# Cached attention pages: the GpSimd queue's share of the loads goes to the scalar engine's queue

## The chip, the cores and the metric

The kernel runs on one core of a Trainium2 chip. The metric is the device time of one execution in microseconds; lower is better. Before the change the median of 3 runs is 4224.7 us (4219.03 to 4230.78).

## What is computed

Two layers of a decoder trunk for 512 prompt tokens and 8 sampled sequences of 4 new tokens each, with the same weights. A layer is half a feed-forward, a mixer with three branches (A: gated chunks, B: forgetting attention, C: matrix memory), a gated merge, and half a feed-forward. The part that matters here is branch B of the sampled sequences: each attends to 1024 cached positions, which lie in 8 pages of 128 rows per sequence, found through a page table.

```python
def fox_sample(q, k_new, v_new, lf_new, k_pages, v_pages, lf_pages):
    k = jnp.concatenate([k_pages.reshape(Bd, past, H_B, DH_B), k_new], axis=1)
    v = jnp.concatenate([v_pages.reshape(Bd, past, H_B, DH_B), v_new], axis=1)
    ...
    F = jnp.cumsum(lf, axis=1)
    out = fox_block(q, k, v, F[:, past:], F, kpos[past:], kpos)   # softmax(q k / 8 + F_t - F_s) v
```

Per layer 64 pages of keys and 64 of values are read, each 128 x 512 float32, 256 KB.

## The kernel before

The program is written out engine by engine: each engine has a list of instructions of its own, and semaphores order them across engines. TensorE is the busiest. Weights come through two slots `W[0]`, `W[1]`, which SyncE (SP) fills in the order of use (`load`, L442).

The cached pages are handled in quads. A quad is one page of each of 4 sequences; a layer has 32 quads: 0 to 7 the keys of sequences 0 to 3, 8 to 15 the keys of sequences 4 to 7, 16 to 31 the values in the same two groups. `PLACES` holds three quads in SBUF; quad n goes to place n % 3, so it may be loaded once quad n - 3 is used. TensorE says so with the semaphore `s_quad`, one count per used quad, and both loading queues wait until it has reached n - 2. Quad 2's place is shared with the prompt's attention, so quad 2 waits for the last of 32 maxima there (`s_max`). Each quad's loads are split over two queues: SP loads the first `share(n)` pages (2, or 3 in every fourth quad) and the GpSimd queue (POOL) the rest (2, or 1). `load_quad` reads the page number from the table into a register of the issuing engine (L417) and starts the transfer (L418). SP runs its list between two weight loads of the merge, POOL right after its loads of the cached forget values (L521), which it issues before the prompt's attention begins.

TensorE's side: prompt attention; then, for each of two groups, scores of the new keys (tile `q`), 8 quads of keys into PSUM (tile `g`), and four more matmuls that add the forget values; then for each group transposes of the probabilities (L559, tile `tb`) and 8 quads of values. Before each quad, `quad_in` waits for the pages of both queues.

ScalarE's side at that point: the last copy of the prompt's attention (L1188), one exponential per group (L1195, L1197), and per group two copies of turned probabilities (L1201, L1204). Its list holds no page load. The stores of results go through its queue (`store`, L958).

Of the kernel before, what the change touches and what calls it, by code (L numbers as in the profile page):

```python
# [35 lines left out]
PAGES, PAGE = 8, 128  # L36
# [111 lines left out]
def build(nc, d, out):  # L148
    ctx = ExitStack()
    with ctx:  # L150
# [9 lines left out]
        def sem(name):  # L160
            return ctx.enter_context(nc.semaphore(name))
# [184 lines left out]
        s_max = sem("fox_max")  # L346
# [5 lines left out]
        s_lf = sem("past_logf_in")  # L352
        s_lff = sem("past_logf_used")
        s_pgs = [sem(f"pages_in{i}_by_sp") for i in range(3)]
        s_pgp = [sem(f"pages_in{i}_by_pool") for i in range(3)]
        s_quad = sem("quads_used")
        s_lfs = sem("past_logf_summed")
        s_qs = sem("queries_spread")
# [12 lines left out]
        s_outa = sem("outputs_out_act")  # L371
# [30 lines left out]
        QUADS = 4 * PAGES  # L402

        def quad(n):

            return ("cache_k", "cache_v")[n // (2 * PAGES)], n // PAGES % 2, n % PAGES

        def share(n):

            return 3 if n % 4 == 3 else 2  # L410

        def load_quad(eng, l, n, mine, landed):

            cache, g, pg = quad(n)
            for s in mine:
                at = (4 * g + s) * PAGES + pg
                r = eng.value_load(TABLE[0:1, at:at + 1], min_val=0, max_val=POOL - 1)  # L417
                eng.dma_start(PLACES[n % 3][s], d[cache][bass.ds(l * POOL + r, 1)].rearrange("a p n -> (a p) n"))\  # L418
                    .then_inc(landed, 16)
# [68 lines left out]
        @block.gpsimd  # L488
        def _(po):
            po.wait_ge(s_in, 16)  # L490
            small_free = Tally(s_smallf)
            lf_free = Tally(s_lff)
            c0f = Tally(s_c0f)
            for l in range(L):

                small_free.n += 1
                po.wait_ge(s_smallf, small_free.value())
                for dst, name in ((BADA[:], "b_ada"), (GN[:], "g_norm"), (GVA[:], "g_va"), (BS[:], "b_s"),
                                  (WST[:], "w_s"), (WSS[:], "w_s_new"), (BROWS[:], "b_rows"), (GQK[:], "g_qk"),
                                  (WFI[:], "w_rows"), (M0[:], "m0"), (N0[:], "n0")):  # L500
                    src = d[name][bass.ds(l, 1)]
                    if name == "g_va":
                        src = src.rearrange("a n -> (a n)")[None, :].to_broadcast([P, 512])
                    elif name == "b_s":
                        src = src.rearrange("a g n -> (a g) n")[None, :, :].to_broadcast([P, 4, P])
                    elif len(src.shape) == 3:
                        src = src.rearrange("a p n -> (a p) n")
                    else:
                        src = src.rearrange("a p g n -> (a p) g n")
                    po.dma_start(dst, src).then_inc(s_small, 16)  # L510

                c0f.n += 1
                po.wait_ge(s_c0f, c0f.value())
                po.dma_start(CS, d["C0"][bass.ds(l, 1)].rearrange("a p h s v -> (a p) h s v")).then_inc(s_c0, 16)
                lf_free.n += 1
                po.wait_ge(s_lff, lf_free.value())
                for s in range(SEQS):
                    for pg in range(PAGES):
                        at = s * PAGES + pg
                        r = po.value_load(TABLE[0:1, at:at + 1], min_val=0, max_val=POOL - 1)  # L520
                        po.dma_start(LFC[HB * s:HB * s + HB, pg * PAGE:(pg + 1) * PAGE],  # L521
                                     d["cache_f"][bass.ds(l * POOL + r, 1)].rearrange("a h n -> (a h) n"))\
                            .then_inc(s_lf, 16)
                po.wait_ge(s_outa, 16 * (11 * l + 8))
                for n in range(QUADS):
                    if n == 2:
                        po.wait_ge(s_max, 32 * (l + 1))
                    po.wait_ge(s_quad, QUADS * l + max(n - 2, 0))
                    load_quad(po, l, n, range(share(n), 4), s_pgp[n % 3])


        @block.tensor
        def _(pe):
# [11 lines left out]
                                               pvm=s_pvm, m=s_m).items()}  # L545
            c0 = Tally(s_c0, 16)
            pin_sp = [Tally(s, 16) for s in s_pgs]
            pin_po = [Tally(s, 16) for s in s_pgp]
            step = [0]

            def wait(tally, n=1):
                tally.n += n
                pe.wait_ge(tally.sem, tally.value())
# [14 lines left out]
            def weights():  # L568
                s = step[0] % 2
                step[0] += 1  # L570
                wait(w_in[s])
                return s
# [72 lines left out]
            for _ in range(L):  # L645
# [89 lines left out]
                for h in range(HC):  # L735
                    for j in range(TILES):
                        n = h * TILES + j
# [107 lines left out]

                def quad_in(n):
                    wait(pin_sp[n % 3], share(n))
                    wait(pin_po[n % 3], 4 - share(n))

                wait(t["qs"])  # L850
                wait(t["lfs"])
                for g in range(2):
                    wait(t["ln"])
                    for s in range(4):
                        r = slice(32 * s, 32 * s + 32)
                        for hp in range(4):
                            mm(Q[r, g, 0:NS], QS[:, hp, 4 * g + s, :, :], QKB[:, 4 + hp, NP:T], hp == 0, False)
                    mm(Q[:, g, 0:NS], past_sel[:, g, :], LFE[0:64, :], False, False)
                    mm(Q[:, g, 0:NS], DIAG[0:NS, g, :], seq01, False, False)
                    mm(Q[:, g, 0:NS], ident, new_mask[:, g, :], False, True).then_inc(s_ss, 1)  # L860
                    p = unit()
                    for pg in range(PAGES):
                        n = g * PAGES + pg
                        quad_in(n)
                        for hp in range(4):
                            for s in range(4):
                                last = mm(G[32 * s:32 * s + 32, 2 * p + pg // 4, pg % 4 * P:(pg % 4 + 1) * P],
                                          QS[:, hp, 4 * g + s, :, :], PLACES[n % 3][s][:, hp * P:(hp + 1) * P],
                                          pg % 4 == 0 and hp == 0, False)
                        last.then_inc(s_quad, 1)  # L870
                    for a in range(2):
                        last = mm(G[:, 2 * p + a, :], past_sel[:, g, :], LFC[0:64, a * 512:(a + 1) * 512], False, True)
                    last.then_inc(s_unit, 1)
                for g in range(2):
# [6 lines left out]
                    for pg in range(PAGES):  # L881
                        n = (2 + g) * PAGES + pg
# [18 lines left out]
                for _ in range(KD):  # L901
                    s = weights()
                    for b in range(3):
                        product(unit(), [W[s][:, (k * 3 + b) * P:(k * 3 + b + 1) * P] for k in range(KD)], hk)
                    s = weights()
# [5 lines left out]
                for _ in range(OUT_STEPS // 2):  # L911
                    for _ in range(2):
                        s = weights()
# [8 lines left out]
        def _(ac):  # L922
# [12 lines left out]
            def wait(tally, n=1):  # L935
                tally.n += n
                ac.wait_ge(tally.sem, tally.value())
# [7 lines left out]
            def mine():  # L945
                p = un.take()
                ac.wait_ge(s_unit, un.u.value())
                return p
# [4 lines left out]
            def drained(ins, p):  # L953
                ins.then_inc(s_dr[p], 1)
# [76 lines left out]
            for l in range(L):  # L1031
# [73 lines left out]
                for h in range(HC):  # L1105
# [8 lines left out]
                    for j in range(TILES):  # L1114
                        n = h * TILES + j
# [50 lines left out]
                for hp in range(4):  # L1166
# [6 lines left out]
                    for n in range(8):  # L1173
                        it, i = hp * 8 + n, n % TILES
# [13 lines left out]
                    drained(ac.activation(YB[:, hp, 0:NP], G[:, 2 * p, :], ACT.Copy), p)  # L1188
                wait(t["p"], 32)

                for g in range(2):
                    p = mine()
                    wait(t["smx"])
                    nm, s1, s2 = (SMALL[:, c:c + 1] for c in (26 + 6 * g, 27 + 6 * g, 28 + 6 * g))
                    drained(ac.activation(SSC[g][:, 0:PAST].rearrange("p (a n) -> p a n", a=2),  # L1195
                                          G[:, 2 * p:2 * p + 2, :], ACT.Exp, bias=nm, accum_out=s1), p)
                    ac.activation(SSC[g][:, PAST:PAST + NS], Q[:, g, 0:NS], ACT.Exp, bias=nm, accum_out=s2)\  # L1197
                        .then_inc(s_sex, 1)
                for g in range(2):
                    wait(t["pst"])  # L1200
                    ac.activation(PT[g][:, 0:8, :].rearrange("p (a b) n -> p a (b n)", a=2), TB[:, :, :],  # L1201
                                  ACT.Copy).then_inc(s_ptk, 1)
                    wait(t["pst"])
                    ac.activation(PT[g][0:NS, 8, :], Q[0:NS, g, 0:P], ACT.Copy).then_inc(s_ptk, 1)  # L1204
                un.take(2)

                ac.wait_ge(s_outa, outs.value())
# [539 lines left out]
```

## Time and profile before

| | us |
|---|---|
| median of 3 runs (lowest, highest) | 4224.7 (4219.03, 4230.78) |
| the profiled execution | 4219.62 |
| its span, first to last instruction | 4218.0 |
| TensorE matmul busy | 3710.1 (88%) |
| ScalarE busy | 820.2 (19%) |
| GpSimd busy | 137.4 (3%) |

The busy time of POOL holds its DMA instructions; SP and ScalarE issue theirs from the sequencer, which isn't counted as busy. The span falls into stages with different limits, and the pages are read in two of them, at about 1241 to 1362 us (layer 0) and 3332 to 3456 us (layer 1).

### The profile page before, as it was taken

What the parts mean: (1) busy time and instruction counts of PE and PEld (TensorE: products, weight loads), DVE (VectorE), ACT (ScalarE), POOL (GpSimd) and SP (SyncE); (2) the same over time, 40 slices, a digit from 0 to 9 for tenths busy, and PEclk for the clock granted to TensorE, in tenths of its full rate; (3) what the DMA queues carried; (4) which work ended last, traced back from release to release, by engine and by line L of the source; (5) the groups of instructions that cost most, each with busy time, mean ns of one, the idle gap of its engine ahead of it and who ended that gap; (6) DMA issues with size and microseconds to landing.
All of it is one profiled execution on the core that took longest, in us unless ns stands there. A gap on an engine that the chain in (4) does not pass through costs nothing.

```text
span 4218.0 us, 49519 instructions
## 1 busy us (share of the span) xinstructions
PE 3710.1 (88%) x21398; PEld 2990.1 (71%) x21398; DVE 1219.9 (29%) x1892; ACT 820.2 (19%) x1075; POOL 137.4 (3%) x268
## 2 busy tenths in 40 slices
PE   5799999878777999899967999998777769999999
PEld 2499985545443888899935999854544438879999
DVE  4533330141310111433355333302332101114333
ACT  4421211211220000221154212112012100012221
POOL 0000000002002000000000000000120010000000
PEclk8799999869555999999988999997685569999999
DMA  7422121102017112222264221111020252221221
GB/s 274 170 95 86 73 78 71 40 12 75 11 54 246 68 68 93 80 81 89 82 242 157 76 103 72 66 67 40 13 76 10 96 204 76 75 88 63 98 81 72
DMA packets 62572, 381.66 MB, mean 90 GB/s; under 512 B 11298, under 2 KB 12674, under 8 KB 42514
## 3 DMA queue, kind: packets, MB, share of 16 engines
q1 hardware_dynamic: 44930, 337.40, 21.5%
q0 software_dynamic: 14400, 34.09, 2.4%
q10 hardware_dynamic: 3024, 7.00, 0.4%
q8 instruction: 169, 2.77, 0.3%
q14 instruction: 49, 0.40, 0.0%
HBM read 369.21 MB, written 9.23 MB: 90 GB/s over the span
## 4 chain that ended last, share of the span: by engine, by line
PE 79%; DVE 10%; DMA 5%; ACT 3%; issue 1%; SPq 1%; POOL 0%; ACTq 0%; DVEq 0%; POOLq 0%
PE g L556 73%; PE q L556 5%; DMA w<-in_w_ada 3%; DVE ada_w_lo L1371 2%; ACT ada_w_hi L1037 1%; DVE area L1557 1%; PE tb L559 1%; DMA area<-in_cache_k 1%; DMA area<-in_cache_v 1%; DVE area L1584 1%; DVE area L1488 1%; SPq L417 1%; DVE area L1270 1%; DVE area L1594 1%; DVE area L1262 1%
## 5 line engine op out<-in xcount | busy, mean ns | idle before, releaser
L556 PE MATMUL g<-h,w 128*128 128x272 f32 x2816 | 667.3, 399 | 16.0 <-DVE h L1276 14.9
L556 PEld LDWEIGHTS g<-h,w 128*128 128x128 f32 x2816 | 543.8, 194 | 135.9 <-issue 16.1
L556 PE MATMUL g<-h_hi,w_hi 128*128 128x272 f32 x2816 | 596.0, 294 | 47.2 <-DVE h_lo L1282 47.2
L556 PE MATMUL g<-h_hi,w_lo 128*128 128x272 f32 x2816 | 591.1, 292 | 0.0
L556 PE MATMUL g<-h_lo,w_hi 128*128 128x272 f32 x2816 | 590.5, 291 | 0.0
L981 ACT ACTIVATE w_hi<-w 128x1024 fp32r<-128x1024 f32 (+2 forms) x240 | 274.6, 1146 | 1199.3 <-PE g L556 1199.3
L556 PEld LDWEIGHTS g<-h_hi,w_hi 128*128 128x128 f32 x2816 | 450.3, 192 | 56.5 <-issue 35.2
L556 PEld LDWEIGHTS g<-h_hi,w_lo 128*128 128x128 f32 x2816 | 450.7, 191 | 0.0
L556 PEld LDWEIGHTS g<-h_lo,w_hi 128*128 128x128 f32 x2816 | 450.2, 192 | 0.0
L1295 DVE TENSOR_TENSOR w_lo<-w,w_hi 128x1024 fp32r<-128x1024 f32 (+2 forms) x240 | 319.3, 1332 | 366.5 <-ACT w_hi L981 363.2
L556 PE MATMUL g<-area,w 128*128 128x272 f32 x1280 | 296.4, 393 | 3.8 <-DVE area L1641 3.8
L556 PE MATMUL g<-acts_hi,w_lo 128*128 128x272 f32 x1408 | 291.4, 288 | 0.0
L556 PE MATMUL g<-acts_hi,w_hi 128*128 128x272 f32 x1408 | 291.1, 288 | 0.0
L556 PE MATMUL g<-acts_lo,w_hi 128*128 128x272 f32 x1408 | 290.3, 288 | 0.0
L556 PEld LDWEIGHTS g<-area,w 128*128 128x128 f32 x1280 | 243.0, 190 | 54.6 <-issue 4.6
L556 PE MATMUL g<-ada_w_hi,cond_hi_lo 128*18 128x512 f32 x288 | 133.9, 465 | 111.7 <-DVE ada_w_lo L1371 111.4
L556 PE MATMUL q<-area 128*32 128x512 f32 (+4 forms) x496 | 182.6, 861 | 44.9 <-DMA area<-in_cache_v 38.5
L556 PEld LDWEIGHTS g<-acts_hi,w_hi 128*128 128x128 f32 x1408 | 221.3, 188 | 0.0
L556 PEld LDWEIGHTS g<-acts_lo,w_hi 128*128 128x128 f32 x1408 | 221.2, 189 | 0.0
L556 PEld LDWEIGHTS g<-acts_hi,w_lo 128*128 128x128 f32 x1408 | 219.8, 189 | 0.0
L556 PE MATMUL g<-w,h 128*128 128x512 f32 (+1 forms) x480 | 207.7, 592 | 0.0
L556 PE MATMUL g<-area 128*64 128x128 f32 (+2 forms) x480 | 141.7, 486 | 58.7 <-DVE area L1481 30.5
(214 smaller groups left out, 2840.4 us busy)
## 6 DMA issues: line engine op xcount, KB each, us to landing
w<-in_w_up SPq DMA_DIRECT2D x44, 2048.0 KB, 7.4
w<-in_w_ada SPq DMA_DIRECT2D x36, 2048.0 KB, 7.5
w<-in_w_in SPq DMA_DIRECT2D x16, 2048.0 KB, 7.5
w<-in_w_down SPq DMA_DIRECT2D x16, 1536.0 KB, 6.6
w<-in_w_gate SPq DMA_DIRECT2D x16, 1536.0 KB, 6.7
w<-in_w_down SPq DMA_DIRECT2D x16, 1280.0 KB, 5.5
area<-in_cache_k SPq DMA_DIRECT2D x72, 256.0 KB, 4.5
area<-in_cache_v SPq DMA_DIRECT2D x72, 256.0 KB, 4.4
```

The costliest lines, as they stand in the source:

```text
L417: r = eng.value_load(TABLE[0:1, at:at + 1], min_val=0, max_val=POOL - 1)
L556: return pe.matmul(o, a, b, start=start, stop=stop, skip_group_check=True, **kw)
L559: return pe.transpose(o, a, idn)
L981: ac.activation(WH[i % 2][:, 0:n], W[slot][:, o:o + n], ACT.Copy).then_inc(s_wh, 1)
L1037: ac.activation(WHA[s][:], W[s][:], ACT.Copy).then_inc(s_wh, 1)
L1262: drained(ve.reciprocal(RS, RS), p)
L1270: link(ve.tensor_tensor(o, X[:, k, :], RS, ALU.mult))
L1295: ve.tensor_tensor(WL[i % 2][:, 0:n], W[(base + step) % 2][:, o:o + n], WH[i % 2][:, 0:n], ALU.subtract).then_inc(s_wl, 1)
L1371: ve.tensor_tensor(WLA[j][:], W[j][:], WHA[j][:], ALU.subtract).then_inc(s_wl, 1)
L1488: link(ve.reciprocal(d_, d_))
L1557: drained(ve.reciprocal(RT[:, m % 2, :], RT[:, m % 2, :]), p)
L1584: link(ve.tensor_tensor_reduce(SCR[:, it % 2, 0:w], Q[:, it % 2, 0:w], NF[:, h % 4, 0:w], 1.0, -BIG, ALU.add, ALU.max, SMALL[:, 18 + it % ...
```

## The change

POOL's list of page loads is taken out, and ScalarE's list gets it. There, the loads stand between ScalarE's own steps of the sampled attention: `pages(n)` issues the loads of all quads below n that have not been issued. Up to quad 9 they come before the first exponential, up to 17 before the second, up to 25 before the second group's copies, and the rest after these. The waits on `s_outa`, `s_max` and `s_quad` are the same as POOL's were. The semaphores that count the landed pages are renamed, and TensorE waits for those.

```diff
@@ block.gpsimd
-                po.wait_ge(s_outa, 16 * (11 * l + 8))
-                for n in range(QUADS):
-                    if n == 2:
-                        po.wait_ge(s_max, 32 * (l + 1))
-                    po.wait_ge(s_quad, QUADS * l + max(n - 2, 0))
-                    load_quad(po, l, n, range(share(n), 4), s_pgp[n % 3])
@@ block.tensor
-                    wait(pin_po[n % 3], 4 - share(n))
+                    wait(pin_ac[n % 3], 4 - share(n))
@@ block.scalar
                 wait(t["p"], 32)
+                loaded = [0]
+                def pages(upto):
+                    for n in range(loaded[0], upto):
+                        if n == 2:
+                            ac.wait_ge(s_max, 32 * (l + 1))
+                        ac.wait_ge(s_quad, QUADS * l + max(n - 2, 0))
+                        load_quad(ac, l, n, range(share(n), 4), s_pga[n % 3])
+                    loaded[0] = upto
+                ac.wait_ge(s_outa, 16 * (11 * l + 8))
                 for g in range(2):
+                    pages((g + 1) * PAGES + 2)
                     p = mine()
                     wait(t["smx"])
...
                 for g in range(2):
+                    pages((g + 2) * PAGES + 2 if g else 2 * PAGES + 2)
                     wait(t["pst"])
...
+                pages(QUADS)
                 un.take(2)
```

## Rows read from the trace of the kernel before

**Rows 1.** The page's head, and the chain that ended last, shares by engine

```profile
span 4218.0 us, 49519 instructions
...
PE 79%; DVE 10%; DMA 5%; ACT 3%; issue 1%; SPq 1%; POOL 0%; ACTq 0%; DVEq 0%; POOLq 0%
```

**Rows 2.** Who waited for the page loads (L418): us in all, times

```profile
  PE g L556: 41.0, 17
  PE q L556: 38.5, 17
```

**Rows 3.** Windows: stretch, length, busy us per engine (instructions), clock, DMA share, GB/s

```profile
1245.00:1250.50 5.50, 5.40 (x142) 4.79 (x140) 0.00 (x0) 0.60 (x1) 0.54 (x1) 1.00 0.15 48
1250.50:1274.50 24.00, 13.33 (x165) 8.21 (x165) 0.00 (x0) 0.00 (x0) 6.97 (x13) 0.59 0.95 318
...
1247.50:1361.90 114.40, 74.36 (x723) 33.99 (x722) 4.27 (x11) 5.16 (x12) 26.82 (x50) 0.58 0.78 267
```

**Rows 4.** The chain that ended last, behind quad 0: start, us, what

```profile
1248.71 0.27 SPq L417
...
1249.42 0.33 SPq L418
...
1249.80 0.27 SPq L417
...
1253.79 5.98 DMA area<-in_cache_k
```

**Rows 5.** Timeline of TensorE: start, us, instructions, [idle before <- what ended it]

```profile
1247.57 2.83 PE L556 MATMUL g<-area,qs 128*32 128x128 f32 x96
...
1277.45 5.02 PE L556 MATMUL g<-area,qs 128*32 128x128 f32 x96
1287.39 1.93 PE L556 MATMUL g<-area,qs 128*32 128x128 f32 x32 [4.93 <-DMA area<-in_cache_k]
...
3338.86 2.83 PE L556 MATMUL g<-area,qs 128*32 128x128 f32 x96
```

**Rows 6.** Timeline of POOL: its first page load, and its page of quad 3

```profile
1012.27 0.57 POOL L418 DMA_DIRECT2D area<-in_cache_k  x1 [0.74 <-issue]
...
1249.88 0.54 POOL L418 DMA_DIRECT2D area<-in_cache_k  x1 [6.78 <-PE g L556]
```

**Rows 7.** Timeline of ScalarE: the last copy before the stage, the first exponential

```profile
1245.84 0.60 ACT L1188 ACTIVATE area<-g 128x512 f32<-128x512 f32 x1 [1.41 <-PE g L556]
1276.22 1.11 ACT L1195 ACTIVATE area<-g,area 128x1024 f32<-128x1024 f32 x1 [29.78 <-DVE area L1609]
...
3337.14 0.60 ACT L1188 ACTIVATE area<-g 128x512 f32<-128x512 f32 x1 [2.43 <-PE g L556]
```

**Rows 8.** Landing of pages: POOL's first four, then SP's one at 1249.4

```profile
DMA to landing us min/median/max: 2.7/3.0/3.3
...
DMA to landing us min/median/max: 2.7/2.7/2.7
```

**Rows 9.** Queue instructions of the page loads, 1240 to 1362: ns min/median/max

```profile
L417 SPq TENSOR_LOAD <-table x68: 263/269/288, 1240.2 to 1353.9; - x68
L417 POOLq TENSOR_LOAD <-table x52: 282/290/303, 1240.3 to 1351.7; - x52
...
L418 SPq DMA_DIRECT2D area<-in_cache_k x32: 332/333/341, 1241.0 to 1295.1; - x32
```

**Rows 10.** SP's first register loads and issue of the layer, and ScalarE's stores beside

```profile
L417 SPq TENSOR_LOAD <-table x4: 464/836/1527, 1032.0 to 1037.6; - x4
...
L418 SPq DMA_DIRECT2D area<-in_cache_k x1: 352/352/352, 1033.0 to 1033.0; - x1
...
L958 ACTq DMA_DIRECT2D out_v<-area x2: 392/459/526, 1032.2 to 1032.6; - x2
```

**Rows 11.** Who waited for POOL's page loads alone: us in all, times

```profile
  PE g L556: 6.8, 4
  PE q L556: 4.8, 4
```

More of the change, by code:

```diff
@@ L354, in build @@
         s_pgs = [sem(f"pages_in{i}_by_sp") for i in range(3)]
-        s_pgp = [sem(f"pages_in{i}_by_pool") for i in range(3)]
+        s_pga = [sem(f"pages_in{i}_by_act") for i in range(3)]
         s_quad = sem("quads_used")
@@ L547, in _ @@
             pin_sp = [Tally(s, 16) for s in s_pgs]
-            pin_po = [Tally(s, 16) for s in s_pgp]
+            pin_ac = [Tally(s, 16) for s in s_pga]
             step = [0]
```

## The prediction

> **What bounds the kernel now.** The page comes first: nearly all of the chain that ended last is matmul, and the page transfers show up only at the level of a per cent [rows 1]. So the change can only be worth something inside the two stretches, one a layer, in which cached pages are read. The view of the page loads with their waiters says how much TensorE waits there: 41.0 + 38.5 = 79.5 us in 34 waits over both layers [rows 2]. The windows show what limits such a stretch. Between quad 2 and the end of the first eight quads the 16 DMA engines are 0.95 busy at 318 GB/s; in the 5.5 us ahead of it they are 0.15 busy, because TensorE is still on quads that were loaded earlier; the whole stage of layer 0 lasts 114.4 us [rows 3]. The chain shows the order: when quad 0 is used, SP takes a register load and a DMA issue for each page, the first issue 0.71 us after the release (1248.71 to 1249.42), one page each 1.09 us (1248.71 to 1249.80), and quad 4's last page needs 5.98 us to land in the crowd [rows 4]. TensorE's timeline shows the result: three quads in one go (x96 records, 2.83 us from 1247.57, 0.94 each), then idleness until the pages of the next ones land; after quad 10, used in a run of 5.02 us that starts at 1277.45, it waits 4.93 us for quad 11 [rows 5].
>
> **What the change moves.** Two pages of each quad, one of every fourth: 56 of 128 a layer. What they load and where stays; queue and order differ. On POOL the first four (quads 0 and 1) start at 1012.27, some 235 us ahead of use, and cost nothing [rows 6]. ScalarE reaches the same loads only after its last work on the prompt's attention, the copy at L1188, which starts at 1245.84 (3337.14 in layer 1), 1.73 and 1.72 us before TensorE begins quad 0 (1247.57 and 3338.86) [rows 5, 7].
>
> *Start of the stage.* If ScalarE's queue is free when that copy starts, and one of its pages costs what one of SP's costs, the two pages of quad 0 are issued at 1245.84 + 0.71 = 1246.55 and at 1247.64. A page alone lands in 2.7 us, on POOL's queue as on SP's [rows 8], and the engines are nearly idle here [rows 3]. Quad 0 is complete at 1247.64 + 2.7 = 1250.34 instead of ready at 1247.57: **2.8 us later**. No row shows a page load on ScalarE. Below, the cost is 0: the queue may run ahead of the copy's wait, and then the pages land in time. Above: the copy must end first (0.60), the first register load is slow as SP's first was in a batch (0.464 against 0.269 us, 0.2 more) [rows 9, 10], the landing takes 5.98 instead of 2.7 (3.3 more) and quad 0 runs at the lower clock, 1.93 instead of 0.94 us (1.0 more): 7.9. I take 2.8, since the idle engines and the lone landing are the nearest rows. Quads 1 and 2 then come 2.2 us apart (two pages each); that is hidden, because SP needs 3 × 1.09 us for quad 3 after quad 0 and asks for quad 2's release only after quad 4, 5.5 us on.
>
> *More traffic in the stage.* Four pages that were loaded long before now fall into it. At 318 GB/s a page of 262 kB takes 0.82 us. ScalarE issues its six first pages from 1246.55 to 1252.0; SP's first page of quad 3 follows at 1250.34 + 0.94 + 0.73 = 1252.0. Five of the six go into idle engines, one falls into the crowd: **0.8 us** (0 to 1.6).
>
> *The pages behind ScalarE's own work.* Quads 10, 18 and 26 are asked for only behind an exponential or the copies of turned probabilities. For quad 10 the exponential starts at 1276.22 [rows 7]: 1276.22 + 0.71 + 1.09 + 2.7 = 1280.7, and TensorE needs it at 1277.45 + 5.02 × 2/3 = 1280.8 (both shift alike). If the queue comes free only when the four instructions there end, 1.47 us later, it is 1.4 late. I cost it at nothing: the 4.93 us wait for quad 11, whose SP pages start at quad 8's release, covers it [rows 5]. Without that cover it is 1.4 us at three places in two layers, 8.6 in all (0 at the low end).
>
> *What is queued behind the new waits.* The page of quad 9 waits for quad 6, that of quad 17 for quad 14, that of quad 25 for quad 22; the exponentials and copies behind them need quad 7, 15 and 23 and more. So ScalarE's compute is not held up: nothing. The sigmoids of the merge need TensorE's work of after the stage: nothing. POOL's next loads are those of the following layer: nothing.
>
> *Reaction.* POOL starts its DMA for quad 3 at 1249.88, 1.17 us after the release that SP answers in 0.71 [rows 4, 6]. ScalarE, by SP's rows, is 0.46 us earlier. Only 8 of the 34 waits were ended by POOL's pages (11.6 us) [rows 11]: a gain of 0 to 3.7. I take 0, since DMA engines at 0.95 leave an earlier request to queue.
> The Trainium skill, "DMA: Bandwidth & Descriptors", section "Specifications", gives a first byte after about 1 us on the GpSimd path and 0.6 us on that of SP and ScalarE. By it each moved page would land 0.4 us sooner, an estimate of 3.2 us gained at those 8 waits, which would make 4.0 of the 7.2 below; the lone landings here, 2.7 us on either queue [rows 8], do not show it.
>
> The sum: 2.8 + 0.8 = 3.6 us a layer, 7.2 in all (0 to 19). The profiled execution took 4219.62 us (span 4218.0), so 4226.8 for it; it lies 5.1 below the median of the runs shown, 4224.7, so the median becomes **4231.9, or 4232**. That is +0.17%, and about 0.3% (12.7 us) is what a measurement of this kernel can tell from no change.
>
> **Rivals.**
> (a) *SP's register loads become slow* beside an active ScalarE queue: the slower case. At 1032 to 1038, while ScalarE's stores of v were in flight, SP's register loads took 0.464 to 1.527 us, median 0.836, against 0.269 in the stage [rows 9, 10]. Eight SP pages stand on the path of each eight quads (five for quads 3 and 4, three for quad 7), 64 over both layers: 64 × 0.57 = 36 us, 4268. It decides from 0.09 us a load on (64 × 0.09 + 7.2 = 13). Against: those were stores that read SBUF, with a weight load beside them; POOL's page loads, which also write SBUF, did nothing of the kind.
> (b) *Issues of the two queues exclude each other.* SP's issue at 1033 overlaps one of ScalarE's and takes 0.352 instead of 0.333 [rows 9, 10]; at worst each of the 64 waits out a whole issue: 64 × 0.33 = 21 us, 4253. The overlapping row speaks for 64 × 0.019 = 1.2.
> The Trainium skill, "Perfetto Trace Analysis", section "DMA Instruction — HWDGE (DVE, Sync)", describes a descriptor generator that sequencers share and lock for exclusive use, which speaks against this change; the row agrees that there is a price, not that it is large.
> (c) *The cover of quads 10, 18 and 26 is gone*: 7.2 + 8.6 = 15.8, 4240.5.
> (d) *The quicker reaction counts*: at all 34 waits, 34 × 0.46 = 15.6 less; with the late start 8.4 less, 4216; without it, 4209. Against: 26 of the waits are SP's.
>
> **How the numbers follow.** The forecast 0.60; (a) 0.06; (b) 0.08; (c) 0.12; (d) 0.14, of which 0.04 without a late start. Slower by over 0.3% are (a), (b), (c) and the 0.06 of the forecast that lies near its upper bounds: 0.32. Faster is 0.04. The rest is 0.64. The range reaches down to 4218, 2 us short of (d) at its full price with the late start, and up to 4247, (c) and the 6 us by which single runs differ from their median; it leaves out (a), (b) and the fast end of (d), 0.18.
>
> **What would show it.** Right: TensorE's first run of K quads breaks up; quad 0 starts near 1250.3, quads 1 and 2 some 2.2 us apart, quad 3 near 1260, and the stage is some 3 to 4 us longer in each layer, with SP's register loads still at 0.27 and its issues at 0.33. Wrong: a quad 0 still at 1247.6 (the queue ran ahead), register loads or issues of SP that grew, quads 11, 19 or 27 late by more than the start, or waits on pages that shrank in sum.

## The result and the profile after

The changed kernel takes 4231.82 us (median of 20 runs, 4220.05 to 4240.35). The kernel before, run beside it, takes 4220.01 (20 runs, 4213.25 to 4230.78). The ratio is 1.0025 with an interval of 1.0017 to 1.0033, which is 10.6 us more (7.2 to 13.9; the two medians lie 11.8 apart): a small loss, and within the 0.3% that the prediction called no change. The change does what its diff says. On the page GpSimd's queue (q0) falls from 34.09 to 4.72 MB and ScalarE's (q10) rises from 7.00 to 36.37, the 112 pages of 262 kB; the chain by engine is that of before [rows 1] but for a per cent between DMA and ScalarE. The rows below are the two queues on the page of before, then the head, the queues and the chain on the page of after.

```profile
q0 software_dynamic: 14400, 34.09, 2.4%
q10 hardware_dynamic: 3024, 7.00, 0.4%
```

```profile
span 4235.3 us, 49521 instructions
...
q10 hardware_dynamic: 19152, 36.37, 2.5%
q0 software_dynamic: 5440, 4.72, 0.4%
...
PE 79%; DVE 10%; DMA 6%; ACT 2%; issue 1%; SPq 1%; ACTq 0%; POOL 0%; DVEq 0%; POOLq 0%
```

The profiled execution (span 4235.3) lies above the median; the comparison of times goes by the runs and only durations of single steps by this trace. In the code of after, TensorE's matmuls have line 550, the last copy before the stage line 1182 and the page loads still lines 417 and 418.

The first view to read is the chain that ended last, at the start of the stage in layer 0 (start, us, what). It answers to [rows 7] for the copy and [rows 4] for the issues:

```profile
1244.25 0.04 ACT area L1182
1244.34 0.48 ACTq L417
1245.25 0.36 ACTq L418
1245.64 0.30 ACTq L417
1246.34 2.97 DMA area<-in_cache_k
1249.31 0.14 issue
1249.45 1.69 PE g L550 x32
1251.16 0.27 SPq L417
```

The way from the last copy to the first quad is now one unbroken chain through ScalarE's queue: the copy starts, 0.09 us later the sequencer takes the register load (three semaphore waits that are already fulfilled lie between), the first page is issued at 1245.25, the second at 1246.34, it lands 2.97 us later, and TensorE begins quad 0 at 1249.45. That is 1249.45 − 1244.25 = 5.20 us behind the start of the copy. In before it was 1247.57 − 1245.84 = 1.73 [rows 5, 7].

TensorE's timeline (start, us, instructions, idle time before and what ended it) shows the same from the other side. Quads 0 to 3 of layer 0, then quads 10, 11 and 26, the first small product behind the last quad, quad 0 of layer 1 and its small product:

```profile
1249.45 1.67 PE L550 MATMUL g<-area,qs 128*32 128x128 f32 x32 [3.40 <-DMA area<-in_cache_k]
1251.76 1.76 PE L550 MATMUL g<-area,qs 128*32 128x128 f32 x32 [0.63 <-DMA area<-in_cache_k]
1253.93 1.08 PE L550 MATMUL g<-area,qs 128*32 128x128 f32 x32 [0.42 <-DMA area<-in_cache_k]
1258.26 1.93 PE L550 MATMUL g<-area,qs 128*32 128x128 f32 x32 [3.24 <-DMA area<-in_cache_k]
...
1283.43 1.29 PE L550 MATMUL g<-area,qs 128*32 128x128 f32 x32 [0.19 <-DMA area<-in_cache_k]
1290.16 1.94 PE L550 MATMUL g<-area,qs 128*32 128x128 f32 x32 [5.44 <-DMA area<-in_cache_k]
...
1345.67 1.06 PE L550 MATMUL q<-area 128*32 128x512 f32 x8 [0.37 <-DMA area<-in_cache_v]
...
1367.90 3.60 PE L550 MATMUL g<-cst,area 128*128 128x16 f32 x16
...
3354.28 1.94 PE L550 MATMUL g<-area,qs 128*32 128x128 f32 x32 [3.35 <-DMA area<-in_cache_k]
...
3470.98 3.60 PE L550 MATMUL g<-cst,area 128*128 128x16 f32 x16
```

The run of 96 matmul records of before [rows 5] has broken into three quads that each wait for a page, 3.40 us for the first. Layer 1 does the same: the copy there starts at 3349.13 (row below), quad 0 at 3354.28, 5.15 us later instead of 1.72. ScalarE's timeline has the copies:

```profile
1244.25 0.60 ACT L1182 ACTIVATE area<-g 128x512 f32<-128x512 f32 x1 [1.50 <-PE g L550]
...
3349.13 0.60 ACT L1182 ACTIVATE area<-g 128x512 f32<-128x512 f32 x1 [2.58 <-PE g L550]
```

So the start of the stage is (5.20 − 1.73) + (5.15 − 1.72) = 3.47 + 3.43 = 6.9 us later over both layers. The engines' windows put a number on the idle time. The first row is the time from 0.84 us ahead of the copy to 0.54 us ahead of quad 0, the second the crowd behind it, the third from quad 0 to the small products (columns as in [rows 3]):

```profile
1243.41:1248.91 5.50, 2.64 (x46) 2.23 (x44) 0.00 (x0) 0.60 (x1) 0.00 (x0) 1.00 0.32 100
...
1253.00:1276.60 23.60, 14.88 (x212) 9.17 (x203) 0.00 (x0) 0.00 (x0) 0.00 (x0) 0.57 1.00 328
...
1249.45:1367.90 118.45, 72.35 (x720) 33.64 (x721) 4.27 (x11) 5.16 (x12) 0.00 (x0) 0.60 0.81 265
```

In the first stretch TensorE works 2.64 of 5.50 us, against 5.40 in that of before [rows 3]. In the crowd the DMA engines are 1.00 busy at 328 GB/s, against 0.95 at 318.

The instructions of the queues, 1240 to 1370 us (ns min/median/max), answer to [rows 9]; the two rows at the end are the page loads at 1256 us alone:

```profile
L417 SPq TENSOR_LOAD <-table x66: 264/269/281, 1251.2 to 1358.5; - x66
L417 ACTq TENSOR_LOAD <-table x56: 277/287/482, 1244.3 to 1356.3; - x56
...
L418 SPq DMA_DIRECT2D area<-in_cache_k x31: 332/333/763, 1240.4 to 1298.1; - x31
...
L418 ACTq DMA_DIRECT2D area<-in_cache_k x28: 344/350/640, 1245.2 to 1295.9; - x28
...
L418 SPq DMA_DIRECT2D area<-in_cache_k x1: 763/763/763, 1256.2 to 1256.2; - x1
...
L418 ACTq DMA_DIRECT2D area<-in_cache_k x1: 640/640/640, 1256.4 to 1256.4; - x1
```

SP's register loads take what they took, 269 ns, and its issues 333 ns with two exceptions (763 and 571). ScalarE's take 287 and 350 ns, some 18 ns more each.

### The profile page after: what moved, and what is told of

The parts are those of the page before. It is cut to its first block, busy times and chain, and to the rows that moved or that the text cites. A ratio compares the mean times of both kernels' runs of the same rounds, so it can differ in the third digit from the quotient of the medians.

```text
span 4235.3 us, 49521 instructions
## 1 busy us (share of the span) xinstructions
PE 3719.4 (88%) x21398; PEld 2994.7 (71%) x21398; DVE 1220.0 (29%) x1892; ACT 819.9 (19%) x1075; POOL 77.3 (2%) x156
## 3 DMA queue, kind: packets, MB, share of 16 engines
q10 hardware_dynamic: 19152, 36.37, 2.5%
q0 software_dynamic: 5440, 4.72, 0.4%
## 4 chain that ended last, share of the span: by engine, by line
PE 79%; DVE 10%; DMA 6%; ACT 2%; issue 1%; SPq 1%; ACTq 0%; POOL 0%; DVEq 0%; POOLq 0%
PE g L550 73%; PE q L550 5%; DMA w<-in_w_ada 3%; DVE ada_w_lo L1380 2%; ACT ada_w_hi L1031 1%; DVE area L1566 1%; PE tb L553 1%; DMA area<-in_cache_k 1%; DMA area<-in_cache_v 1%; DVE area L1593 1%; DVE area L1497 1%; SPq L417 1%; DVE area L1279 1%; DVE area L1603 1%; DVE area L1271 1%
```

## The experiments

Three theories stood against each other. All three contain the late start that the rows above show, some 7 us in both layers; they differ on the other 5 of the 12 us by which the medians differ. *A, the late start alone*: ScalarE reaches the pages of quads 0 and 1 only behind the prompt's attention, so that quad 0 waits for them and four more pages fall into the stage. *B, the bytes*: besides the start, the pages hold the DMA engines longer on the hardware queue than on GpSimd's, whenever they are issued. *C, the order*: besides the start, the loads of quads 10, 18 and 26, which stand behind ScalarE's exponentials and copies, come too late.

**GpSimd's queue, made late.** The kernel before, in which GpSimd starts its page loads only when ScalarE has passed the wait of its last copy. No page moves to another queue. A expects 9 to 12 us more than before, B and C the 7 of the start.

```diff
                 po.wait_ge(s_outa, 16 * (11 * l + 8))
+                po.wait_ge(s_late, l + 1)
                 for n in range(QUADS):
...
                 wait(t["p"], 32)
+                ac.sem_inc(s_late, 1)
```

> The kernel before, with one wait more: GpSimd's queue starts its page loads only when ScalarE's queue has passed its last copy of the prompt's attention, the point at which the changed kernel starts them. Everything stays on GpSimd's queue. The changed kernel is 12 us slower than the one before; its trace shows 3.4 us of that at quad 0 in each layer and 2.6 more a layer, on average, later in the stage. Theory A (the late start and the pages that it puts into the busy stage are all of it): 3.4 to 3.7 at quad 0 and 0.8 to 2.6 behind it, so 9 to 12 us slower than before. Theory B (a start of 3.4 a layer, and the rest because the pages move in smaller packets on ScalarE's queue, at 3.04 instead of 2.92 us of DMA time a MB): 7 us slower, DMA time a MB as before. Theory C (a start of 3.4 a layer, and the rest because quads 10, 18 and 26 are loaded behind ScalarE's own steps): 7 us slower.

Measured: 4229.11 us (11 runs, 4222.13 to 4231.88), ratio to before 1.0020 (1.0011 to 1.0029): 8.4 us more (4.6 to 12.2). TensorE's timeline at quads 0 to 2:

```profile
1248.93 1.94 PE L558 MATMUL g<-area,qs 128*32 128x128 f32 x32 [3.95 <-DMA area<-in_cache_k]
1251.43 1.93 PE L558 MATMUL g<-area,qs 128*32 128x128 f32 x32 [0.56 <-DMA area<-in_cache_k]
1253.63 1.08 PE L558 MATMUL g<-area,qs 128*32 128x128 f32 x32 [0.27 <-DMA area<-in_cache_k]
```

The copy starts at 1243.18 here, so quad 0 is 5.75 us behind it (5.69 in layer 1): 4.0 us a layer later than in before, 8.0 in all, of 8.4 measured. The queue of before, made late, loses about as much as the change does, so the late start costs without any move of pages. Between A's 9 to 12 and the 7 of B and C the interval doesn't decide. The version also prices GpSimd's slower answer: its first issue comes 1244.47 − 1243.18 = 1.29 us behind the copy's start (POOL's timeline, row below), ScalarE's in the changed kernel 1.00 us behind it.

```profile
1244.47 0.57 POOL L419 DMA_DIRECT2D area<-in_cache_k  x1 [238.49 <-issue]
```

**ScalarE's queue, made early.** The changed kernel, with the loads of quads 0 and 1 issued ahead of the projection of the prompt's queries, behind a wait that stands there anyway; all other loads where the change has them. A expects the time of before, B and C 5 us more.

```diff
                 ac.wait_ge(s_outa, outs.value())
+                loaded = [0]
+                def pages(upto):
...
+                pages(2)
                 each(8, lambda i, p: ac.activation(halves(QKB[:, i, :]), both(p), ACT.Copy))
```

> The changed kernel, with quads 0 and 1 issued by ScalarE's queue where it waits for its stores, ahead of the projection of the queries, as early as GpSimd did. Quad 0 should start right behind the scores again, as in the kernel before. Theory A: as fast as before, within 2 us. Theory B: 5 us slower than before, in the stage, with 3.03 us of DMA time a MB instead of 2.92. Theory C: 5 us slower than before, with quads 10, 18 and 26 or the quads behind them later, and the DMA time a MB not decisive.

Measured: 4223.99 us (11 runs, 4220.27 to 4225.16), ratio 1.0005 (0.9996 to 1.0013): between 1.7 less and 5.5 more than before. The interval lies wholly below that of the change, so the early start takes back most of the loss; the 5 us of B and C lie inside it, near its end. ScalarE's timeline shows the four loads issued some 306 us ahead of the last copy (start, us):

```profile
939.84 3.55 ACTq L418 DMA_DIRECT2D area<-in_cache_k  x4
...
1246.03 0.60 ACT L1194 ACTIVATE area<-g 128x512 f32<-128x512 f32 x1 [1.39 <-PE g L550]
```

and TensorE's timeline two quads in one go, 1247.76 − 1246.03 = 1.73 us behind the copy as in before; only quad 2 now waits:

```profile
1247.76 1.95 PE L550 MATMUL g<-area,qs 128*32 128x128 f32 x64
...
1252.61 1.08 PE L550 MATMUL g<-area,qs 128*32 128x128 f32 x32 [2.89 <-DMA area<-in_cache_k]
```

**The order of quads 10, 18 and 26.** The changed kernel with these three quads issued ahead of ScalarE's exponentials and copies instead of behind them; the start stays late.

```diff
-                    pages((g + 1) * PAGES + 2)
+                    pages((g + 1) * PAGES + 3)
...
-                    pages((g + 2) * PAGES + 2 if g else 2 * PAGES + 2)
+                    pages((g + 2) * PAGES + 3 if g else 2 * PAGES + 3)
```

> The changed kernel, with quads 10, 18 and 26 issued ahead of ScalarE's exponential or copies instead of behind them; the start is late as in the changed kernel. Theories A and B: as the changed kernel, 11 to 12 us slower than before. Theory C: 7 us slower than before, all of it at quad 0.

Measured: 4230.67 us (12 runs, 4218.83 to 4237.07), ratio 1.0020 (1.0011 to 1.0029), 8.4 us more than before (4.6 to 12.2): not told apart from the change, but C's 7 us lie in the interval as well as A's 11 to 12. That the order is the whole loss is excluded, since then nothing would be left; a gain of a few us from it would not show in intervals of this width. What speaks against C is the trace of after, where the three quads hardly wait (below). The start is late as in after, 1253.46 − 1248.54 = 4.92 us behind the copy in TensorE's timeline:

```profile
1253.46 1.41 PE L550 MATMUL g<-area,qs 128*32 128x128 f32 x32 [3.12 <-DMA area<-in_cache_k]
```

**Both.** The early loads and the other order together.

> Both edits: quads 0 and 1 issued early by ScalarE's queue, and quads 10, 18 and 26 ahead of ScalarE's own steps. The order of the page loads is then that of the kernel before; only the queue differs. Theories A and C: as fast as before, within 2 us. Theory B: 5 us slower than before.

Measured: 4221.74 us (11 runs, 4216.82 to 4228.9), ratio 1.0000 (0.9992 to 1.0009): between 3.4 less and 3.8 more. With its pages early, ScalarE's queue is as good as GpSimd's, all 112 pages included. That is against B, which wanted 5 us even here. B's ground was the DMA time a MB. From quad 0 to the end of layer 0, DMA share divided by rate, it is 0.79 / 268 = 2.95 us in before (row below), 0.81 / 265 = 3.06 in after and 0.77 / 263 = 2.93 in this version, whose pages go through the same queue as those of after:

```profile
1245.65:1363.90 118.25, 71.61 (x721) 33.05 (x720) 4.27 (x11) 5.17 (x12) 0.00 (x0) 0.62 0.77 263
```

So the queue alone doesn't make the DMA time longer; what does in after stays open.

**The change and the kernel before once more**, unchanged, one profile of each, to see how far stretches of one kernel differ between executions.

> The kernel before once more, for a second profile of the stage: how far its length and the DMA time a MB differ between two executions of one kernel. If the 2.1 to 2.9 us that the kernels with ScalarE's queue take longer behind quad 0, in each layer, belong to the queue, a second profile of before stays at 114 to 116 us from quad 0 to the last page matmul. If they are scatter, it reaches 117.

> The changed kernel once more, for a second profile: quad 0 at 5.1 to 5.2 us behind ScalarE's copy in both layers if the start is fixed by the issue order; the stretch behind it at 116.8 to 118.5 us if the queue costs something there, down to 115 if that is scatter.

Measured: 4224.23 and 4225.63 us, one run each; as single runs they say nothing about the ratio. What they are for is this table, made from the timelines of ScalarE and TensorE. The first column runs from the start of the last copy to quad 0, the second from quad 0 to the first small product behind the last quad, in us for layer 0 / layer 1.

| kernel | copy to quad 0 | quad 0 to the end |
|---|---|---|
| before | 1.73 / 1.72 | 114.24 / 115.73 |
| before again | 1.73 / 1.73 | 118.11 / 118.92 |
| after | 5.20 / 5.15 | 118.45 / 116.70 |
| after again | 4.93 / 5.18 | 118.85 / 114.04 |
| GpSimd late | 5.75 / 5.69 | 114.97 / 117.74 |
| ScalarE early | 1.73 / 1.73 | 117.91 / 116.27 |
| other order | 4.92 / 5.02 | 118.81 / 116.83 |
| early, other order | 1.73 / 1.73 | 118.25 / 116.96 |

The windows from quad 0 to the end in layer 0 of before, and of before again, show the difference within one and the same kernel (columns as in [rows 3]):

```profile
1247.57:1361.81 114.24, 74.20 (x721) 33.88 (x721) 4.27 (x11) 5.16 (x12) 26.82 (x50) 0.58 0.79 268
```

```profile
1245.42:1363.53 118.11, 71.80 (x722) 33.84 (x721) 4.28 (x11) 5.17 (x12) 26.81 (x50) 0.60 0.76 259
```

The first column is sharp: it takes three values, by whether the first pages are loaded early (1.73), late by ScalarE (4.9 to 5.2) or late by GpSimd (5.7). The second scatters by up to 3.9 us between two executions of one kernel, and by 4.8 between the layers of one execution, with the same work, so one trace of each kernel can't show a few microseconds behind quad 0. From the traces of before and after alone one would have read 118.45 − 114.24 = 4.2 us more in layer 0 and put it down to the queue; before again takes 118.11. Summed over both layers, the second column averages 234.1 us in the four executions whose first pages are late and 234.1 in the four whose first pages are early: what the late start costs is in the first column, as far as this scatter lets one see.

**A fourth place.** The stage is limited by pages that may only be loaded when a place comes free, so the kernel before was given a fourth place for a quad, made of tiles that are unused in this stage. Quad n then waits for quad n − 4 instead of n − 3, the wait for the prompt's maxima goes from quad 2 to quad 3, and GpSimd keeps its share.

```diff
         PLACES = [[b[:, i] for i in range(4)] for b in (PG, TVP, NF)]
+        PLACES.insert(2, [GVA[:], BS[:].rearrange("p g n -> p (g n)"), WST[:].rearrange("p g n -> p (g n)"), TV[:, 4]])
...
-                    po.wait_ge(s_quad, QUADS * l + max(n - 2, 0))
-                    load_quad(po, l, n, range(share(n), 4), s_pgp[n % 3])
+                    po.wait_ge(s_quad, QUADS * l + max(n - 3, 0))
+                    load_quad(po, l, n, range(share(n), 4), s_pgp[n % 4])
```

> The kernel before (GpSimd's queue keeps its share) with a fourth place for a quad, in three tables that are done by then and a free slab: quad n may load once quad n - 4 is used, quads 0 to 2 are loaded long before the stage and quad 3 at the end of the prompt's attention. If pages that are loaded ahead of the stage are what the late start cost, the opposite holds too: four more pages a layer ahead of it save 4 x 0.82 = 3.3 us a layer, and four more in flight fill the DMA engines in the three pauses between the groups of eight, up to 3.3 us each: 7 to 26 us faster than before. If the DMA engines are the bound whatever is in flight, and the pauses stay, it is 7 us. If the quads wait for SP's issues, 5.5 us for quads 3 and 4, and not for the DMA engines, it is near 0.

Measured: 4186.23 us (6 runs, 4173.17 to 4198.57) against 4222.19 of before beside it, ratio 0.9908 (0.9890 to 0.9925): 39 us less (32 to 46), the only version here that beats both kernels. Who waited for the page loads (us in all, times), against 41.0 and 38.5 in [rows 2]:

```profile
  PE g L557: 31.8, 16
  PE q L557: 28.0, 15
```

The waits shrink by 79.5 − 59.8 = 19.7 us, and the stretch from quad 0 to the end takes 104.35 and 101.84 us: 23.8 us less than in the profile of before and 30.8 less than in that of before again. That was expected up to 26; the rest of the 39 is not in this trace, whose execution is the longest of the six, and was not traced further.

## Why the prediction was right, and where it was off

**The time.** 4232.0 was forecast and 4231.8 measured, but two errors hide in that. The cost is 10.6 us (7.2 to 13.9), not 7.2; and the three runs of before that were given have a median of 4224.7, while 20 runs give 4220.0. The forecast's step from the profiled execution to the median, 5.1 us, came from those three runs and was about as much too large as the cost was too small. That the two cancel is luck; the direction and the mechanism are not.

**Start of the stage, 2.8 a layer: the mechanism right, the term mis-sized.** It measured 3.47 and 3.43 (3.2 to 3.5 with after again). From the copy's start the prediction went 0.71 + 1.09 + 2.7 = 4.50 us; the chain of after gives 1.00 + 1.09 + 2.97 + 0.14 = 5.20. The first register load took 0.48 us, near the slow row of SP's that was kept for the upper bound [rows 10], and 0.09 us went by before it. The landing of the second page and TensorE's reaction took 3.11 instead of 2.7. Both bounds on when the queue comes free fell: it doesn't run ahead of the copy's wait (that would have been 0), nor does it wait for the copy's end (0.60 more); it goes on 0.09 us behind the copy's start. The late loads of GpSimd and the early loads of ScalarE show that this is the cause and not only a coincidence: made late, GpSimd's queue loses 8.4 us and ScalarE's 10.6; early, neither loses anything that can be measured.

One term that the prediction kept for its upper bound, the lower clock, came in part. After its wait quad 0 was worked at a mean granted clock of 0.60 of full speed, and 1.71 us passed from its start to SP's next register load, against 1.14 at 1.00 in before [rows 4, 5]; how much of these 0.57 us reaches the end of the stage no run separates. The windows of these two stretches, before and after (columns as in [rows 3]):

```profile
1247.57:1248.71 1.14, 1.14 (x45) 1.14 (x48) 0.00 (x0) 0.00 (x0) 0.00 (x0) 1.00 0.00 0
```

```profile
1249.45:1251.16 1.71, 1.67 (x32) 1.22 (x32) 0.00 (x0) 0.00 (x0) 0.00 (x0) 0.60 0.80 217
```

**Quads 1 and 2.** They were to follow 2.2 us apart and to be hidden. They follow after 2.31 and 2.17, and quad 3 starts at 1258.26, 8.81 us behind quad 0, where the forecast had it at 1260, 9.7 behind. The cover held.

**More traffic, 0.8 a layer: open.** The start makes 6.9 of the 10.6; 3.7 us (0.3 to 7.0) are left, in which 1.6 us for the four pages has room. But GpSimd made late has the same four pages in its stage, and there the start alone gives 8.0 of 8.4. The crowd's DMA share of 1.00 after 0.95 fits this term, but the scatter behind quad 0, up to 3.9 us a layer, forbids reading it out of one trace, and the averages of the table, 234.1 and 234.1, show nothing of it. The term is argued, not shown, and where the 3.7 us go stays open.

**Quads 10, 18 and 26, costed at nothing: held.** In layer 0 quad 10 waited 0.19 us, quad 26 0.37 and quad 18 not at all, and in layer 1 none of the three; quad 11 behind quad 10 waited 5.44 us as it did 4.93 before [rows 5]: the cover is there. Putting the three ahead of ScalarE's own steps changed nothing that can be measured. (The 8.6 us that the prediction set on this rival is a slip: six times 1.4 is 8.4.)

**Reaction, costed at nothing: held, as far as it can be seen.** The waits that GpSimd's pages alone ended were 11.6 us in 8 [rows 11]; ScalarE's pages alone end these in after (us in all, times), of which quad 0 of the two layers makes 3.40 + 3.35 = 6.8:

```profile
  PE g L550: 11.8, 8
  PE q L550: 0.4, 1
```

Quad 0 apart, the waits that ScalarE's pages alone ended are 5.4 us, 6.2 less than GpSimd's, and no gain in time goes with it. With the early loads and either order no gain is seen, though one of 3 us lies inside those intervals.

From issue to landing, the six pages that GpSimd issues from 1244.47 on when made late (first row) took 0.3 us longer in the median than the six that ScalarE issues from 1245.25 on in after (second row); in layer 1 it is 3.1 against 2.9:

```profile
DMA to landing us min/median/max: 3.0/3.2/3.4
...
DMA to landing us min/median/max: 2.6/2.9/3.2
```

Of the 0.4 us a page that the prediction worked out from the Trainium skill, "DMA: Bandwidth & Descriptors", section "Specifications", 0.2 to 0.3 show in these landings of 256 KB pages.

**The rivals.** (a), slow register loads of SP, fell: 269 ns in the median and 281 at most, beside 56 register loads and 56 issues of ScalarE. The row it went by stood beside stores [rows 10]. (b), issues that exclude each other, fell too. In layer 0 of after 34 of SP's 67 issues overlap one of ScalarE's, and 32 of these take SP 332 to 342 ns, as alone. An issue of ScalarE takes 344 to 363 ns alone and mostly up to 374 in an overlap, as in the pair at 1264.5:

```profile
L418 ACTq DMA_DIRECT2D area<-in_cache_k x1: 374/374/374, 1264.5 to 1264.5; - x1
L418 SPq DMA_DIRECT2D area<-in_cache_k x1: 333/333/333, 1264.6 to 1264.6; - x1
```

In two pairs both are long: 763 and 640 ns at 1256.2, and 571 and 617 ns at 1293.9. Together they cost SP some 0.7 us in layer 0, against 64 × 0.33 at worst; and before has two long issues of SP as well (726 and 605 ns), with no ScalarE issue beside them. The lock that the Trainium skill, "Perfetto Trace Analysis", section "DMA Instruction — HWDGE (DVE, Sync)", describes could show only in those two pairs and in the 30 ns: the other overlaps here show no issue that waits for another. (c), the cover gone, and (d), the reaction, fell as said above. None of the slower or faster cases came about. One reading of the prediction was too strong: the chain that ended last is 79% matmul, with 10% VectorE [rows 1], not nearly all; nothing in the sum hangs on it.

**The sum of the waits on pages** was offered as a sign, and is none: it is 79.5 us in before [rows 2], 88.3 in before again, 86.5 in after and 86.7 in after again.

## What to carry to other kernels

When a transfer moves to another queue, ask first where in that queue's program it will stand, and only then what it costs there: here the queue itself cost nothing that could be measured, and the lost lead of four pages, issued behind the last step that stands in their way, cost 3.5 us at each of two stage starts. Loads whose place is free early belong at the last point of the program that lies before a long wait, as the early version shows. Where a stage waits for places to come free, one more place (0.9% here) is worth far more than the choice of queue.

## What the runs showed of the hardware that was not expected

- In after, ScalarE's queue begins a register load 0.09 us after the ACTIVATE ahead of it has started (1244.25 to 1244.34), while that copy still runs for another 0.5 us.
- The first register load of ScalarE's queue in a layer takes 0.48 us in layer 0 and 0.47 in layer 1, the following ones 0.28 to 0.30. A pause alone doesn't make it slow: in the early version the load at 1246.12, 303 us behind the one before it, takes 0.28.
- SP and ScalarE issue page loads at the same time: 34 of SP's 67 issues in layer 0 overlap one of ScalarE's, and in all but two of these SP's is as quick as alone.
- A stretch of 114 us with the same instructions differs by 0.4 to 3.9 us between two executions of one kernel (118.45 and 118.85 in layer 0 of after, 114.24 and 118.11 in layer 0 of before) and by 4.8 between the layers of one (118.85 and 114.04), nearly as much as the whole effect of the change in a layer, 5.3. What it hangs on was not looked for.
